# A mixer's output projection in plain float32, in place of three products of split halves

## The chip, the core and the metric

The kernel runs on one core of one Trainium2 chip. The metric is the device time of one execution in microseconds (us); lower is better. Four engines compute: TensorE (PE; its weight loads are listed apart as PEld), VectorE (DVE), ScalarE (ACT) and GpSimd (POOL). SyncE (SP) issues nearly all transfers, in the order of its program, into one queue that 16 DMA engines serve.

## What is computed

One layer: an attention and pooling mixer, and behind it a mixture of 32 experts of which every token takes 4. The weights of the experts are 402 MB of the kernel's 456 MB of transfers. The change is in the last product of the mixer. Cut to what matters:

```python
merged = g_attn * (attn @ w_br_attn) + g_pool * (pool @ w_br_pool)   # 256 x 1024
y = merged @ w_out[l]                                                # 1024 x 1024
x = x + gate1 * rmsnorm(y, post1_g[l])
h = rmsnorm(x, pre2_g[l]) * (1.0 + scale2) + shift2
y = moe(h, router_w[l], router_b[l], w_gu[l], b_gu[l], w_dn[l], b_dn[l])
x = x + gate2 * rmsnorm(y, post2_g[l])
```

## The kernel before

Every engine has a program of its own, written out by hand; semaphores tie them together, and nothing is reordered. The engines' programs around the change run as follows.

**Weights of the mixer** come in 46 units of 1 MB (`MIX_UNITS`) into a ring of 7 slots (`RING`). The last are br_pool 2 (slot 6) and w_out 0 to 3 (slots 0 to 3); ada 2.6 and 2.7 lie in slots 4 and 5. SP issues unit u once unit u-7 is released (`released`).

**Split units.** w_in and w_out are multiplied as three products of halves. ACT copies half a unit to `w_hi` as fp32r (`split_hi`, L1019), DVE writes what is left of it to `w_lo` (`split_lo`, L1276), and PE multiplies hi by hi, hi by lo and lo by hi (`project_split`, L453 to L455; L556 to L558 for w_in). The activations are split alike, into `act_hi` (L1102) and `act_lo` (L1282). A split unit is released to SP once DVE has made its second `w_lo`, thus before PE has used it. Three pairs of halves lie in SBUF; PE gives one back with `pair_used`. br_attn (L653) and br_pool (L666) are multiplied in plain float32, straight from the ring.

**w_out on PE.** `turn_merged(0)` transposes half of `merged` (L679) into two PSUM banks; `project_split` 0 follows, then `turn_merged(1)`, `project_split` 1, `ada_summed(2, 6)` (L483) and `spread_over(1, 4)` (L509), then 2 and 3. A unit holds 2 of the 8 blocks of 128 rows, and a block is multiplied into 4 quarters of the result (two token tiles t by two halves h of 512 columns): 8 steps a unit, 32 in all, three products each. Behind each of the 8 steps of unit 2 and the first four of unit 3 stands one small product (`in_third`, `in_fourth`: L490 and the router's constant part, L696), 12 in all. Behind the fifth step of unit 3 stands the router's bias (L719), then come the last three steps and `spread_over(2, 6)`.

**What follows on the other engines.** ACT squares each finished quarter (L972). DVE waits for L719, copies the logits' constant part, scales the router's weights, builds a diagonal (L1399), multiplies the four quarters by the gain (L1426) and adds them to x (L1439). PE then transposes x (L732), multiplies by the router's weights (L742, L748), and after top-4 on DVE the experts begin: gate and up products at L831, down at L860, the sum over tokens at L812 and L1564.

**Weights of the experts.** One expert has four transfers of 2 MB for w_gu (into `pairs`, L345) and two of 2 MB for w_dn (L350). The four buffers of w_gu, pairs 0 to 3, lie over the mixer's ring: pair 2 over slots 4 and 5, pair 0 over slots 0 and 1, pair 1 over slots 2 and 3, and pair 3 over slot 6 and `act_hi`. Expert 0 takes them in the order 2, 0, 1, 3 (`GU_ORDER`). SP issues: w_dn of expert 1 first half; pair 2; pair 0 (waits for w_out 0 and 1 to be released); w_dn of expert 1 second half (waits for `ada_done`); pair 1 (waits for w_out 2 and 3); pair 3 (waits until PE has used all split halves); w_dn of expert 0 twice. Then SP waits for `base_ready`, the order of the experts that DVE writes after routing, and issues the w_gu of the next expert at L378, each MB as PE gives its buffer back.

Of the kernel before, what the change touches and what calls it, by code (L numbers as in the profile page):

```python
# [79 lines left out]

SPLIT_UNITS = [u for u, (name, _) in enumerate(MIX_UNITS) if name in ("w_in", "w_out")]
PARTS, PART_W, PAIRS = 2 * len(SPLIT_UNITS), SLOT_W // 2, 3
# [9 lines left out]
def build(nc, x, c, ada_w, ada_b, pre1_g, post1_g, pre2_g, post2_g, w_in, pool_w, pool_b, pool_scale,  # L92
# [8 lines left out]
    with ctx:  # L101
        def sb(name, shape, dt=f32):
            return ctx.enter_context(nc.sbuf_tensor(name, shape, dt))
# [5 lines left out]
        with nc.sbuf_tensor("ring", [P, RING, SLOT_W], f32) as ring, \  # L109
# [4 lines left out]
            pass  # L114
        pairs = sb("pairs", [P, UNITS // 2, 2 * SLOT_W])
        const = sb("const", [P, CONST_W])
        rows = sb("rows", [N_ROWS, P])
# [52 lines left out]
        def col(name, a=0, b=None):  # L170
# [69 lines left out]
                 "a_masked", "o_done", "attnT_ready", "mix_done", "mixT_ready", "pool_done", "even_done",  # L240
                 "poolT_ready", "brA_done", "brA_ready", "brP_done", "brP_ready", "m_turned",
                 "diag_ready", "spread_done", "spread_ready", "x1_ready",
# [189 lines left out]
        def _(pe):  # L432
# [5 lines left out]
            def parts_of(name, i):  # L438

                p0 = 2 * SPLIT_UNITS.index(unit_of(name, i))  # L440
                for p in (p0, p0 + 1):
                    pe.wait_ge(lo_ready, p + 1)
                    yield p % 2, w_hi[:, p % PAIRS, :], w_lo[:, p % PAIRS, :]

            def project_split(name, i, bank, n_k, between=None):


                for half, whi, wlo in parts_of(name, i):
                    kk = 2 * i + half
                    for t, h in ((0, 0), (0, 1), (1, 0), (1, 1)):  # L450
                        at, ws = slice(t * P, (t + 1) * P), slice(h * BANK, (h + 1) * BANK)
                        o = ps[:, bank + 2 * t + h, :]
                        mm(o, act_hi[:, kk, at], whi[:, ws], start=(kk == 0), stop=False)  # L453
                        mm(o, act_hi[:, kk, at], wlo[:, ws], start=False, stop=False)
                        last = mm(o, act_lo[:, kk, at], whi[:, ws], start=False, stop=(kk == n_k - 1))  # L455
                        if kk == n_k - 1 and (t, h) != (1, 1):
                            last.then_inc(s["y_done"], 1)
                        if (t, h) == (1, 1):
                            last.then_inc(pair_used, 1)
                        if between is not None:  # L460
                            between(4 * half + 2 * t + h)

            def in_pairs(two, i):
# [220 lines left out]
            pe.wait_ge(s["brA_ready"], 4)  # L684
            pe.wait_ge(act_lo_ready, 5)
            project_split("w_out", 0, 0, DB)
            turn_merged(1)
            pe.wait_ge(act_lo_ready, 6)
            project_split("w_out", 1, 0, DB)
            ada_summed(2, 6)  # L690
            pe.wait_ge(act_lo_ready, 7)
            spread_over(1, 4)
# [28 lines left out]

            project_split("w_out", 2, 0, DB, in_third)
            pe.wait_ge(act_lo_ready, 8)
            project_split("w_out", 3, 0, DB, in_fourth)
            spread_over(2, 6)
# [199 lines left out]
        def _(act):  # L925
# [172 lines left out]
            gate_block(6)  # L1098
            split_hi(28, 29, 30)
            for n in range(4):  # L1100
                act.wait_ge(s["m_turned"], n + 1)
                A(act_hi[:, 2 * n:2 * n + 2, :], ps[:, m_bank[n], :].rearrange("p (b t) -> p b t", t=SEQ), ACT.Copy)\  # L1102
                    .then_inc(act_hi_ready, 1)
            split_hi(31, 32, 33)
            act.wait_ge(s["ada_done"], 2)
            deal(nc.scalar.copy, 0, 6)
            act.wait_ge(s["spread_done"], 1)
            A(spread[:, :].rearrange("p (h n) -> p h n", h=2), ps[:, 4:6, :], ACT.Copy).then_inc(s["spread_ready"], 1)
            split_hi(34, 35)
            load_table(ACT.Sqrt)  # L1110
# [96 lines left out]
        def _(dve):  # L1207
# [71 lines left out]
            def act_lo_from(n, src, a, b):  # L1279

                dve.wait_ge(act_hi_ready, n)
                V.tensor_tensor(act_lo[:, a:b, :], src, act_hi[:, a:b, :].bitcast(f32), ALU.subtract)\  # L1282
                    .then_inc(act_lo_ready, 1)
# [89 lines left out]
            ada(15)  # L1373
            split_lo(28)

# [7 lines left out]

            def merged_lo(n):

                dve.wait_ge(s["m_turned"], n + 1)
                act_lo_from(5 + n, ps[:, m_bank[n], :].rearrange("p (b t) -> p b t", t=SEQ), 2 * n, 2 * n + 2)

            gated(0, 0)
            gated(1, 0)  # L1390
            gated(0, 1)
            merged_lo(0)
            gated(1, 1)
            split_lo(29)
            merged_lo(1)
            split_lo(30)

# [3 lines left out]

            merged_lo(2)
            split_lo(31)
            merged_lo(3)
            diagonal(1)
            split_lo(32, 33)
            dve.wait_ge(s["spread_done"], 1)
# [3 lines left out]
            link(factor(3, 5 * DB, "post2_g", 0.0))  # L1411
            split_lo(34, 35)
            dve.wait_ge(s["logit0_done"], 1)
# [335 lines left out]
```

## Time and profile before

| | us |
|---|---|
| median of 3 runs | 1144.58 (1143.36 to 1144.66) |
| the profiled execution, its own time | 1145.77 |
| its span (first to last instruction) | 1144.0 |
| PE busy | 971.0 |
| DVE busy | 399.9 |
| ACT busy | 188.2 |
| moved by DMA, mean over the span | 456.10 MB at 399 GB/s |

The profiled execution took 1.8 us more than its span and 1.2 us more than the median. A time in the rows below is one of its span. A float32 product shows as two records (the count behind the x), an fp32r product as one; the end of a record is modelled, so the distance between starts tells what a product costs.

### The profile page before, as it was taken

Reading aid. Unit: us, or ns where it says so; the run is one execution under the profiler, and the core shown is the slowest. Engines: PE = TensorE matmul, PEld = TensorE weight load, DVE = VectorE, ACT = ScalarE, POOL = GpSimd, SP = SyncE. Lnnn points to the kernel's source line nnn. Section 1 sums busy time; section 2 is a strip of 40 time slices with the busy share of each in tenths; the row PEclk is TensorE's granted clock in tenths of the full one; section 3 lists DMA queues with packets and bytes.
Section 4 is the critical chain, followed back from the end, with each engine's and each line's share of the span. In section 5 each row is a group of like instructions: output and inputs, shape, how many; then the busy total and the mean of one; then the engine's idle time right before and its main releaser. Section 6 shows DMA issues by size and latency. Waiting matters only on the chain.

```text
span 1144.0 us, 16505 instructions
## 1 busy us (share of the span) xinstructions
PE 971.0 (85%) x6289; PEld 363.8 (32%) x6290; DVE 399.9 (35%) x680; ACT 188.2 (16%) x310; POOL 9.4 (1%) x14
## 2 busy tenths in 40 slices
PE   5999999998797979696978789998878788888785
PEld 2877547432232222121212223232222222222221
DVE  0776584732222222222222222223222222222225
ACT  2685114311000000000010100100000000000002
POOL 0001000000000000000000000000000000000000
PEclk9999999999899989999999999999999999989998
DMA  9997497899999999999999998999999999999995
GB/s 376 386 347 284 175 353 278 331 427 430 430 426 429 429 430 429 431 429 430 428 430 429 431 430 351 400 429 430 429 430 428 431 428 430 430 430 427 431 428 220
DMA packets 44176, 456.10 MB, mean 399 GB/s; under 512 B 4662, under 2 KB 5658, under 8 KB 15962
## 3 DMA queue, kind: packets, MB, share of 16 engines
q1 hardware_dynamic: 42240, 453.13, 94.8%
q10 hardware_dynamic: 1914, 2.67, 0.7%
q8 instruction: 15, 0.25, 0.1%
q14 instruction: 7, 0.06, 0.0%
HBM read 454.73 MB, written 1.05 MB: 398 GB/s over the span
## 4 chain that ended last, share of the span: by engine, by line
DMA 56%; PE 35%; DVE 4%; ACT 3%; issue 2%; ACTq 0%; SPq 0%; DVEq 0%
DMA pairs<-in_w_gu 52%; PE ps L831 13%; PE ps L812 6%; DMA hv<-in_w_dn 3%; PE ps L860 3%; PE ps L666 2%; PE ps L556 1%; PE ps L558 1%; PE ps L557 1%; PE ps L638 1%; DMA ring<-in_ada_w 1%; PE ps L453 1%; ACT w_hi L1019 1%; PE ps L653 1%; DMA rows<-in_pool_scale 1%
## 5 line engine op out<-in xcount | busy, mean ns | idle before, releaser
L831 PE MATMUL ps<-pairs,area 128*32 128x512 f32 x3136 | 394.9, 639 | 111.0 <-DMA pairs<-in_w_gu 111.0
L1564 DVE TENSOR_TENSOR merged<-merged,ps 128x2048 f32<-128x2048 f32 x33 | 75.5, 2288 | 563.2 <-PE ps L812 563.2
L831 PEld LDWEIGHTS ps<-pairs,area 128*32 128x32 f32 x3136 | 94.4, 111 | 400.3 <-issue 302.6
L860 PE MATMUL ps<-pairs,areas 128*64 128x512 f32 (+1 forms) x544 | 113.6, 595 | 4.8 <-ACT areas L1160 4.8
L1156 ACT ACTIVATE area<-area 128x512 f32<-128x512 f32 x33 | 20.8, 630 | 579.3 <-DVE area L1538 579.3
L812 PE MATMUL ps<-ye,areas 64*128 64x512 f32 x272 | 76.6, 686 | 0.7 <-ACT ye L1164 0.7
L771 PE MATMUL ps<-x_sb,area 128*64 128x512 f32 x272 | 65.9, 605 | 1.1 <-DVE area L1513 0.3
L860 PEld LDWEIGHTS ps<-pairs,areas 128*64 128x64 f32 (+1 forms) x544 | 36.1, 133 | 70.4 <-issue 69.6
L1276 DVE TENSOR_TENSOR w_lo<-ring,w_hi 128x1024 fp32r<-128x1024 f32 x36 | 44.6, 1252 | 31.4 <-ACT w_hi L1019 31.3
L1164 ACT ACTIVATE ye<-ps 128x512 f32<-128x512 f32 x33 | 19.7, 597 | 190.3 <-PE ps L860 190.3
L1019 ACT ACTIVATE w_hi<-ring 128x1024 fp32r<-128x1024 f32 x36 | 37.4, 1056 | 71.1 <-DMA ring<-in_w_out 32.3
L812 PEld LDWEIGHTS ps<-ye,areas 64*128 64x128 f32 x272 | 26.2, 208 | 53.3 <-issue 51.7
L1538 DVE TENSOR_SCALAR area<-ps 128x512 f32<-128x512 f32 x33 | 22.8, 691 | 51.3 <-PE ps L831 51.0
L556 PE MATMUL ps<-w_hi,act_hi 128*128 128x512 f32 x96 | 38.1, 397 | 0.9 <-DVE w_lo L1276 0.9
L860 PE MATMUL ps<-hv,areas 128*32 128x512 f32 (+1 forms) x256 | 32.4, 596 | 6.9 <-DMA hv<-in_w_dn 6.9
L1554 DVE TENSOR_TENSOR area<-ps,fac 128x256 f32<-128x256 f32 x68 | 28.6, 421 | 26.8 <-PE ps L800 26.8
L557 PE MATMUL ps<-w_lo,act_hi 128*128 128x512 f32 x96 | 37.4, 390 | 0.0
L558 PE MATMUL ps<-w_hi,act_lo 128*128 128x512 f32 x96 | 37.4, 390 | 0.0
L860 PE MATMUL ps<-areas 128*32 128x512 f32 (+1 forms) x256 | 32.5, 598 | 4.5 <-ACT areas L1160 4.5
L1544 DVE SCALAR_TENSOR_TENSOR area<-area 128x512 f32<-128x512 f32 x33 | 35.9, 1087 | 1.1
L844 PE MATMUL ps<-const,area 128*128 128x128 f32 x132 | 21.7, 287 | 15.9 <-DVE area L1544 15.9
L771 PEld LDWEIGHTS ps<-x_sb,area 128*64 128x64 f32 x272 | 16.6, 136 | 50.3 <-issue 33.9
(244 smaller groups left out, 774.7 us busy)
## 6 DMA issues: line engine op xcount, KB each, us to landing
pairs<-in_w_gu SPq DMA_DIRECT2D x124, 2048.0 KB, 24.4
pairs<-in_w_dn SPq DMA_DIRECT2D x32, 2048.0 KB, 30.4
areas<-in_w_dn SPq DMA_DIRECT2D x16, 2048.0 KB, 28.1
hv<-in_w_dn SPq DMA_DIRECT2D x16, 2048.0 KB, 32.3
ring<-in_ada_w SPq DMA_DIRECT2D x24, 1024.0 KB, 8.0
ring<-in_w_in SPq DMA_DIRECT2D x14, 1024.0 KB, 10.9
pairs<-in_w_gu SPq DMA_DIRECT2D x8, 1024.0 KB, 11.7
ring<-in_w_out SPq DMA_DIRECT2D x4, 1024.0 KB, 8.4
```

The lines of the kernel that those rows point to most:

```text
L556: mm(o, act_hi[:, kk, at], whi[:, ws], start=(kk == 0), stop=False)
L557: mm(o, act_hi[:, kk, at], wlo[:, ws], start=False, stop=False)
L558: last = mm(o, act_lo[:, kk, at], whi[:, ws], start=False, stop=(kk == DB - 1))
L771: last = mm(ps[CAP * h:CAP * h + CAP, GATHER, :], pick[:, t, :], x_sb[:, t, h * BANK:(h + 1) * BANK], start=(t == 0), stop=(t == TT - 1))
L812: last = mm(ps[:, TURN + 2 * t + h, :], pickT[CAP * h:CAP * h + CAP, t * P:(t + 1) * P], ye[CAP * h:CAP * h + CAP, :], start=True, stop=True)
L831: last = mm(hidden(q, c), xg[:, kk % 4, rows_at:rows_at + PART], both(unit, q), start=False, stop=(kk == GU_UNITS - 1), skip_group_check=True)
L860: last = mm(ps[at:at + PART * parts, DOWN, :], lhs, unit[:, ws], start=(u == 0 and (r == 0 or parts == 1)), stop=(u == DN_UNITS - 1 and (r ...
L1019: A(w_hi[:, p % PAIRS, :], raw, ACT.Copy).then_inc(hi_ready, 1)
L1276: V.tensor_tensor(w_lo[:, p % PAIRS, :], part_of(p)[1], w_hi[:, p % PAIRS, :].bitcast(f32), ALU.subtract).then_inc(lo_ready, 1)
L1544: V.scalar_tensor_tensor(out=act_sb.rearrange("s (i x) -> s x i", i=2), in0=u_clip.rearrange("s (x i) -> s x i", i=2), scalar=1.0, in1=g_a ...
L1554: V.tensor_tensor(xg_m[:, :, own], ps[:, XTURN, :].rearrange("p (j s) -> p j s", s=P)[:, :, own], over(fac[:, 2, 4 * h:4 * h + 4], CAP), A ...
L1564: V.tensor_tensor(yacc[:, :, :], yacc[:, :, :], ps[:, TURN:8, :].rearrange("p (t h) n -> p t (h n)", t=TT), ALU.add)\
```

## The change

w_out is no longer among the split units (`PARTS`, the number of halves, falls from 36 to 28). `project` multiplies each of the 32 steps in one float32 product, from the ring slot (moving) and `act_out` (stationary). `act_out` is the transposed `merged` in float32, which ACT copies once from PSUM; it lies where `act_hi` lay. The eight `split_hi`, the eight `split_lo` and the four subtractions `merged_lo` go. A unit of w_out now counts as used, and is released to SP, when PE has finished its 8 products (`unit_used`). The extra `act.wait_ge(pair_used, PARTS)` stands behind work that has used all halves of w_in.

```diff
-SPLIT_UNITS = [u for u, (name, _) in enumerate(MIX_UNITS) if name in ("w_in", "w_out")]
+SPLIT_UNITS = [u for u, (name, _) in enumerate(MIX_UNITS) if name == "w_in"]
...
+        at = RING * SLOT_W
+        act_out = pairs[:, :, :].rearrange("p u n -> p (u n)")[:, at:at + DB * SEQ].rearrange("p (b t) -> p b t", t=SEQ)
...
-            def project_split(name, i, bank, n_k, between=None):
-
-
-                for half, whi, wlo in parts_of(name, i):
+            def project(i, between=None):
+
+                u = unit_of("w_out", i)
+                arrived(u)
+                w = slot_of(u).rearrange("p (k n) -> p k n", n=D)
+                pe.wait_ge(s["mT_ready"], i + 1)
+                for half in range(2):
                     kk = 2 * i + half
                     for t, h in ((0, 0), (0, 1), (1, 0), (1, 1)):
-                        at, ws = slice(t * P, (t + 1) * P), slice(h * BANK, (h + 1) * BANK)
-                        o = ps[:, bank + 2 * t + h, :]
-                        mm(o, act_hi[:, kk, at], whi[:, ws], start=(kk == 0), stop=False)
-                        mm(o, act_hi[:, kk, at], wlo[:, ws], start=False, stop=False)
-                        last = mm(o, act_lo[:, kk, at], whi[:, ws], start=False, stop=(kk == n_k - 1))
-                        if kk == n_k - 1 and (t, h) != (1, 1):
+                        last = mm(ps[:, 2 * t + h, :], act_out[:, kk, t * P:(t + 1) * P],
+                                  w[:, half, h * BANK:(h + 1) * BANK], start=(kk == 0), stop=(kk == DB - 1))
+                        if kk == DB - 1 and (t, h) != (1, 1):
                             last.then_inc(s["y_done"], 1)
-                        if (t, h) == (1, 1):
-                            last.then_inc(pair_used, 1)
                         if between is not None:
                             between(4 * half + 2 * t + h)
+                last.then_inc(unit_used, 1)
...
-            split_hi(28, 29, 30)
+            act.wait_ge(pair_used, PARTS)
             for n in range(4):
                 act.wait_ge(s["m_turned"], n + 1)
-                A(act_hi[:, 2 * n:2 * n + 2, :], ps[:, m_bank[n], :].rearrange("p (b t) -> p b t", t=SEQ), ACT.Copy)\
-                    .then_inc(act_hi_ready, 1)
-            split_hi(31, 32, 33)
+                A(act_out[:, 2 * n:2 * n + 2, :], ps[:, m_bank[n], :].rearrange("p (b t) -> p b t", t=SEQ), ACT.Copy)\
+                    .then_inc(s["mT_ready"], 1)
```

**PE where w_out begins.** Before, from the last unit of br_pool to the first of the 32 steps:

```order
L666 MATMUL ps<-ring,areas 128x512 [waits unit_in6]
L666 MATMUL ps<-ring,areas 128x512 x7
L679 MATMUL ps<-const,merged 128x128 [waits brP_ready]
L679 MATMUL ps<-const,merged 128x128 x7
L453 MATMUL ps<-w_hi,act_hi 128x512 [waits lo_ready,act_lo_ready,brA_ready]
L454 MATMUL ps<-w_lo,act_hi 128x512
L455 MATMUL ps<-w_hi,act_lo 128x512
```

Now, to the second half of `merged`; L456 is the product of `project`, L667 and L680 are the lines 666 and 679 of before:

```order
L667 MATMUL ps<-ring,areas 128x512 [waits unit_in6]
L667 MATMUL ps<-ring,areas 128x512 x7
L680 MATMUL ps<-const,merged 128x128 [waits brP_ready]
L680 MATMUL ps<-const,merged 128x128 x7
L456 MATMUL ps<-ring,pairs 128x512 [waits mT_ready,unit_in0,brA_ready]
L456 MATMUL ps<-ring,pairs 128x512 x7
L680 MATMUL ps<-const,merged 128x128 [waits brP_ready]
```

Eight products of one kind stand where 24 of three kinds stood, and the first waits for ACT's copy (`mT_ready`) and the loaded unit, no longer for DVE.

**DVE from the last gated quarter to the diagonal.** Before (L1276 is `split_lo`, L1282 the subtraction for `act_lo`, L1399 the diagonal):

```order
L1282 TENSOR_TENSOR act_lo<-ps,act_hi 128x512 [waits act_hi_ready,m_turned]
L1379 TENSOR_TENSOR areas<-ps,area 128x512 [waits unit_used]
L1382 TENSOR_TENSOR merged<-merged,areas 128x512 [waits dve_step]
L1276 TENSOR_TENSOR w_lo<-ring,w_hi 128x1024 [waits hi_ready]
L1282 TENSOR_TENSOR act_lo<-ps,act_hi 128x512 [waits act_hi_ready,m_turned]
L1276 TENSOR_TENSOR w_lo<-ring,w_hi 128x1024 [waits hi_ready]
L1282 TENSOR_TENSOR act_lo<-ps,act_hi 128x512 [waits act_hi_ready,m_turned]
L1276 TENSOR_TENSOR w_lo<-ring,w_hi 128x1024 [waits hi_ready]
L1282 TENSOR_TENSOR act_lo<-ps,act_hi 128x512 [waits act_hi_ready,m_turned]
L1399 TENSOR_TENSOR areas<-const,fac 128x1024
```

Now:

```order
L1377 TENSOR_TENSOR merged<-merged,areas 128x512 [waits dve_step]
L1374 TENSOR_TENSOR areas<-ps,area 128x512 [waits unit_used]
L1377 TENSOR_TENSOR merged<-merged,areas 128x512 [waits dve_step]
L1385 TENSOR_TENSOR areas<-const,fac 128x1024
L1390 COPY areas<-mod 128x1024 [waits spread_done]
```

DVE reaches the diagonal right behind the gated quarters.

**SP's transfers behind the mixer.** Before, from pair 2 to the wait for the order of the experts:

```order
L345 DMA pairs<-in_w_gu 128x4096 [waits ada_added]
L345 DMA pairs<-in_w_gu 128x4096 [waits lo_ready]
L350 DMA hv<-in_w_dn 128x4096 [waits ada_done]
L345 DMA pairs<-in_w_gu 128x4096 [waits lo_ready]
L345 DMA pairs<-in_w_gu 128x4096 [waits pair_used,unit_used]
L350 DMA pairs<-in_w_dn 128x4096 x2
L374 TENSOR_LOAD base [waits base_ready]
```

Now:

```order
L347 DMA pairs<-in_w_gu 128x4096 [waits ada_added]
L347 DMA pairs<-in_w_gu 128x4096 [waits unit_used]
L352 DMA hv<-in_w_dn 128x4096 [waits ada_done]
L347 DMA pairs<-in_w_gu 128x4096 [waits unit_used]
L347 DMA pairs<-in_w_gu 128x4096 [waits pair_used,unit_used]
L352 DMA pairs<-in_w_dn 128x4096 x2
L376 TENSOR_LOAD base [waits base_ready]
```

The order is the same; pairs 0 and 1 wait for PE's products of w_out where they waited for DVE's halves.

## Rows read from the trace of the kernel before

**Rows 1.** The page, shares of the chain that ended last, by engine.

```profile
DMA 56%; PE 35%; DVE 4%; ACT 3%; issue 2%; ACTq 0%; SPq 0%; DVEq 0%
```

**Rows 2.** Chain of waits in order of time: start us, us, what.

```profile
197.62 1.28 DVE area L1426 x2
...
201.36 1.52 PE ps L732 x8
...
217.15 4.71 PE ps L831 x40
...
245.89 5.58 PE ps L831 x48
251.63 20.61 DMA pairs<-in_w_gu
```

**Rows 3.** PE's timeline: start us, us, line, form, count, idle before and its releaser.

```profile
168.19 0.47 PE L453 MATMUL ps<-w_hi,act_hi 128*128 128x512 f32 x1 [1.09 <-issue]
...
168.96 0.40 PE L453 MATMUL ps<-w_hi,act_hi 128*128 128x512 f32 x1
...
173.76 1.03 PE L679 MATMUL ps<-const,merged 128*128 128x128 f32 x8
174.55 0.48 PE L453 MATMUL ps<-w_hi,act_hi 128*128 128x512 f32 x1
...
177.14 0.39 PE L455 MATMUL ps<-w_hi,act_lo 128*128 128x512 f32 x1
177.74 0.50 PE L453 MATMUL ps<-w_hi,act_hi 128*128 128x512 f32 x1 [0.21 <-DVE w_lo L1276]
...
180.73 1.06 PE L483 MATMUL ps<-hv,const 128*32 128x512 f32 x8
...
190.80 0.47 PE L453 MATMUL ps<-w_hi,act_hi 128*128 128x512 f32 x1
...
191.72 0.47 PE L453 MATMUL ps<-w_hi,act_hi 128*128 128x512 f32 x1
...
195.36 0.40 PE L719 MATMUL ps<-rb_sb,const 1*128 1x32 f32 x2
...
197.64 0.39 PE L455 MATMUL ps<-w_hi,act_lo 128*128 128x512 f32 x1
...
201.36 3.51 PE L732 MATMUL ps<-const,x_sb 128*128 128x128 f32 x16 [1.61 <-DVE x_sb L1439]
```

**Rows 4.** br_pool's line 666: durations in ns (least, median, most), first and last start.

```profile
L666 PEld LDWEIGHTS ps<-ring,areas x48: 190/190/190, 144.5 to 164.7; 128*128 128x128 f32 x48
L666 PE MATMUL ps<-ring,areas x48: 592/592/592, 145.0 to 165.1; 128*128 128x512 f32 x48
```

**Rows 5.** ACT's and DVE's timelines around the copies, and ACT's last square.

```profile
166.70 1.08 ACT L1102 ACTIVATE act_hi<-ps 128x512 fp32r<-128x512 f32 x2 [4.04 <-PE ps L679]
```

```profile
167.40 0.69 DVE L1282 TENSOR_TENSOR act_lo<-ps,act_hi 128x512 fp32r<-128x512 f32 x1
```

```profile
199.12 0.58 ACT L972 ACTIVATE areas<-ps 128x512 f32<-128x512 f32 x1
```

**Rows 6.** SP's timeline of transfers issued.

```profile
190.35 8.09 SPq L345 DMA_DIRECT2D pairs<-in_w_gu  x2
198.49 0.90 SPq L350 DMA_DIRECT2D pairs<-in_w_dn  x2
219.14 7.90 SPq L378 DMA_DIRECT2D pairs<-in_w_gu  x8
```

**Rows 7.** Stretches: busy us of PE, PEld, DVE, ACT, POOL, PEclk, DMA share, GB/s.

```profile
202.50:205.90 3.40, 3.39 (x35) 2.68 (x37) 3.08 (x7) 2.55 (x10) 0.00 (x0) 0.50 0.98 419
205.90:214.50 8.60, 8.21 (x66) 4.17 (x58) 6.82 (x42) 4.98 (x9) 0.00 (x0) 1.00 1.00 428
214.60:220.40 5.80, 5.08 (x50) 2.29 (x54) 3.54 (x18) 0.38 (x1) 0.00 (x0) 1.00 0.07 14
220.50:251.60 31.10, 30.43 (x242) 9.07 (x234) 10.89 (x19) 2.70 (x5) 0.00 (x0) 1.00 1.01 420
```

More of the change, by code:

```diff
@@ L240, in build @@
                  "a_masked", "o_done", "attnT_ready", "mix_done", "mixT_ready", "pool_done", "even_done",
-                 "poolT_ready", "brA_done", "brA_ready", "brP_done", "brP_ready", "m_turned",
+                 "poolT_ready", "brA_done", "brA_ready", "brP_done", "brP_ready", "m_turned", "mT_ready",
                  "diag_ready", "spread_done", "spread_ready", "x1_ready",
@@ L684, in _ @@
             pe.wait_ge(s["brA_ready"], 4)
-            pe.wait_ge(act_lo_ready, 5)
-            project_split("w_out", 0, 0, DB)
+            project(0)
             turn_merged(1)
-            pe.wait_ge(act_lo_ready, 6)
-            project_split("w_out", 1, 0, DB)
+            project(1)
             ada_summed(2, 6)
-            pe.wait_ge(act_lo_ready, 7)
+            pe.wait_ge(s["mT_ready"], 3)
             spread_over(1, 4)
@@ L720, in in_fourth @@
                         .then_inc(s["logit0_done"], 1)
-            project_split("w_out", 2, 0, DB, in_third)
-            pe.wait_ge(act_lo_ready, 8)
-            project_split("w_out", 3, 0, DB, in_fourth)
+            project(2, in_third)
+            project(3, in_fourth)
             spread_over(2, 6)
@@ L1108, in _ @@
             A(spread[:, :].rearrange("p (h n) -> p h n", h=2), ps[:, 4:6, :], ACT.Copy).then_inc(s["spread_ready"], 1)
-            split_hi(34, 35)
             load_table(ACT.Sqrt)
@@ L1373, in _ @@
             ada(15)
-            split_lo(28)
             def gated(t, h):
@@ L1382, in gated @@
                 V.tensor_tensor(half, half, prod[:, t, :], ALU.add).then_inc(s["brP_ready"], 1)
-            def merged_lo(n):
-                dve.wait_ge(s["m_turned"], n + 1)
-                act_lo_from(5 + n, ps[:, m_bank[n], :].rearrange("p (b t) -> p b t", t=SEQ), 2 * n, 2 * n + 2)
             gated(0, 0)
@@ L1391, in _ @@
             gated(0, 1)
-            merged_lo(0)
             gated(1, 1)
-            split_lo(29)
-            merged_lo(1)
-            split_lo(30)
             def diagonal(f):
@@ L1400, in diagonal @@
                     .then_inc(s["diag_ready"], 1)
-            merged_lo(2)
-            split_lo(31)
-            merged_lo(3)
             diagonal(1)
-            split_lo(32, 33)
             dve.wait_ge(s["spread_done"], 1)
@@ L1411, in _ @@
             link(factor(3, 5 * DB, "post2_g", 0.0))
-            split_lo(34, 35)
             dve.wait_ge(s["logit0_done"], 1)
```

## The prediction, made before the changed kernel ran

> **What bounds the kernel now.** I read the page's chain first: DMA holds 56% of it and PE 35% [rows 1]. Taken alone, that says that PE's work in the mixer is cheap to change. The shares are an average over two stages, though, so I followed the chain in order of time. It is on DMA for long stretches only from 251.63 us on; ahead of that it runs through the mixer and the router and reaches the first product of the experts, on PE, at 217.15 [rows 2]. The stretches show why DMA can't run ahead of this. All buffers are full at 214.5, and the queue moves 14 GB/s until 220.4 and then 420 GB/s without a pause [rows 7]. What starts it again is the transfer issued at 219.14 [rows 6], which needs the order of the experts and PE's first use of a buffer. So the whole stream of expert weights hangs on the moment at which routing ends, and a microsecond more or less before it should move the end of the kernel by a microsecond. DMA's idle 5.8 us ahead of the restart is slack for transfers that come before it, and for nothing else.
>
> The part that changes lies on this chain: PE runs from 168.19 to the bias product L719 at 195.36 with hardly a gap [rows 3]. L719 is the anchor for what comes after: DVE waits for it, and its row of work leads to L1426 at 197.62 and to the transposes of x at 201.36 [rows 2, 3]. I therefore ask when L719 starts in the changed kernel.
>
> **The price of a step.** Seven steps of three fp32r products lie between 168.96 and 173.76: 4.80 / 7 = 0.686 us each, 0.229 a product [rows 3]. The new step is one float32 product of exactly br_pool's form, 128x512 moving from the ring against 128x128 stationary. Its 48 records, two a product, start from 144.98 to 165.1 (the row rounds the first to 145.0): 20.1 / 47 = 0.428 a record, 0.856 a step [rows 4]. The new step costs 0.170 us more, although it takes the place of three. By these rows a float32 product costs as much as 0.856 / 0.229 = 3.7 fp32r products, and only three are saved.
>
> **The parts on PE's path.**
> - Start. Before, the first step waited for ACT's copy and then DVE's subtraction of it, 167.40 + 0.69 = 168.09, and began at 168.19. Now it waits for ACT's first copy alone: the two copies start at 166.70 and take 1.08 together, so the first ends at about 167.3, and PE should begin at 167.4 [rows 3, 5]. **-0.8 us.**
> - Units 0 and 1: 16 steps by 0.170, **+2.7 us.**
> - The wait for DVE's `w_lo` in unit 1 goes. The step before it ends 0.23 after 177.14, thus at 177.37, and the next starts at 177.74 [rows 3]. **-0.4 us.**
> - The turn of the second half of `merged` (173.76 to 174.55), `ada_summed` and `spread_over` stay as they are. What they wait for comes earlier or in time: DVE's diagonal stands right behind the gated quarters now, and ACT has nothing between its copies.
> - Steps before L719 in units 2 and 3: 8 + 5 = 13 by 0.170, **+2.2 us.**
> - The 12 small products between them. With one of them a step takes 191.72 - 190.80 = 0.92 us, thus 0.92 - 0.686 = 0.234 for the small product [rows 3]. The trace shows none between float32 steps. Lower bound: a transpose, also a full 128-column load and a short product, takes (174.55 - 173.76) / 8 = 0.10 [rows 3]; that would save 12 x 0.134 = 1.6 us. Upper bound: its two records each have a load as long as those of rows 4, 0.19, and both stand bare: 0.38, or +1.8 us over 12. I take the value of the same instruction at the same place, 0.234: **0.**
> - The last three steps behind L719: +0.5 us on PE, hidden. They end at L719 + 0.33 + 3 x 0.856 = +2.9, or +3.1 with a product's modelled tail. ACT's square of the last quarter starts at 199.12, +3.76 behind L719, and the transposes of x at +6.0, after 1.61 us in which PE waited for DVE [rows 3, 5]. The cover is 0.7 us; were it gone, the 0.5 would be paid.
>
> Sum: -0.8 + 2.7 - 0.4 + 2.2 = **+3.7 us** at L719 and, through unchanged work, at the restart of the stream.
>
> **The parts off the path.** Eight copies on ACT, eight subtractions of weights and four of activations on DVE go; apart from the two waits already counted PE did not wait for them, so their 20 us or so of engine time bring nothing. Pairs 0 and 1 are released later, by PE. Pair 0 moves from about 178 to 182 us, with the second half of expert 1's w_dn behind it, and the queue empties again before pair 1. Pair 1 matters more: it goes from 190.35 [rows 6] to the end of w_out, L719 + 3.1, about 202. The four transfers pair 1, pair 3 and w_dn of expert 0, 8.39 MB, then stand in one row. Before, the last three flowed until 214.5, 16 us behind their issue at 198.4 to 199.4 [rows 6, 7]. Now: issue at L719 + 3.1, 1.3 us until data flows (219.14 to 220.4), and 8.39 MB at 428 GB/s, 19.6 us: the queue is empty at L719 + 24.0. The restart is due at L719 + 220.4 - 195.36 = +25.0. **Cost 0, with 1.0 us of cover.** The buffers that expert 0 needs (pair 1 in its middle, w_dn at its end) have landed long before in either case.
>
> **A rule against this sum.** PE's loads are 0.19 us each, and loads of full 128-row weights start while the product before them runs: in br_pool the last load starts at 164.7, and its product, the last, at 165.1, with no break in the spacing of 0.428 [rows 4]. The Trainium skill, "TensorE: Matmul & The Clock Gate", Part 3, says that a weight load overlaps a running matmul only when it goes to another row group. By that rule loads would be bare here, the spacing would be load plus stream, and fewer loads would make the change a gain. The trace does not agree. I keep it below as a rival, with its price from rows.
>
> **Rivals.**
> 1. *Same.* The small products get cheap between steps of one format (down to -1.6 us), or the stretch at half clock shrinks: from 202.5 to 205.9 the granted clock is 0.50, that is 1.2 of 2.4 GHz, right behind PE's wait of 1.61 us for x [rows 3, 7]. With the later end of w_out that wait gets shorter by 0.5. At full clock the 3.4 us of work would save at most 1.7, half of it likely, since DVE paces the transposes. Shift: 3.7 - 1.6 to 3.7 - 1.6 - 0.9, +1.2 to +2.1 us; middle 1146.3. For it: the half-clock stretch follows on PE's idle time. Against: 0.234 was measured on the same instruction. Chance 0.15.
> 2. *Faster: the loads are partly bare.* A step before has 3 loads of 0.19, now 2. If each avoided load had stood on PE's path, 32 x 0.19 = 6.1 us would go: 3.7 - 6.1 = -2.4, 1142.2. It decides from 3.7 / 32 = 0.12 us of each load, and only beyond 0.19 would it be measured as faster. Against it: 0.229 a product leaves no room for 0.19 of load beside a stream of 512 columns, and the 0.856 of rows 4 has its loads in it. Chance 0.04.
> 3. *Slower still: the bunched transfers set the restart.* If 8.39 MB flow at 380 GB/s instead of 428, as a queue of mixed transfers might, they take 22.1 us, 2.5 more, of which 1.0 is covered: +5.2, 1149.8. The same place would hold a bare load at the small products (+1.8). Chance 0.08.
> 4. *Same: the shift is absorbed later.* This needs idle DMA after 220.5. There is none to 251.6 (420 GB/s, share 1.01) [rows 7]. Chance 0.03.
>
> **How the numbers follow.** The profiled execution's own time is 1145.77; with +3.7 it would be 1149.5. It is 1.2 above the median of the runs, and a comparison uses medians, so I forecast 1144.58 + 3.7 = **1148.3 us**, chance 0.70. A measurement of this kernel tells about 0.2%, 2.3 us, from no change. Slower by more than that: the forecast and rival 3, 0.78. Within it: rivals 1 and 4, 0.18. Faster: rival 2, 0.04. Range: downwards the bound of the small products (3.7 - 1.6) and half a microsecond of clock, 1146.1; upwards their other bound, 3.7 + 1.8, with a little of rival 3, 1150.2. That leaves out rival 2 and the ends of 1 and 3.
>
> **What would show it.** In the changed profile: 32 float32 products at L456 with a spacing of 0.856; the first at 167.4; L719's successor at about 199.1; the first product of the experts at 220.9; the restart of the stream at about 224 after at most 1 us of idle DMA, with a continuous queue since 203; then the same intervals to the end. Wrong would be a spacing in w_out below 0.8 us, a restart less than 24 us behind L719's successor, or a shift at 217 us that is not found at the end.

## The result, and the profile after

| | before | changed |
|---|---|---|
| median, us | 1144.49 (1143.36 to 1145.08, 6 runs) | 1149.69 (1149.02 to 1151.87, 6 runs) |
| ratio, 95% interval | | 1.0046 [1.0036, 1.0056] |
| the profiled execution's span, us | 1144.0 | 1150.0 |

The changed kernel is slower by 5.2 us. The forecast was 3.7.

The page of the changed kernel, the shares of its chain, which answer to [rows 1]: two points have gone from DMA to PE.

```profile
DMA 54%; PE 37%; DVE 4%; ACT 2%; issue 2%; ACTq 0%; SPq 0%; DVEq 0%
```

PE's timeline of the changed kernel through w_out, which answers to [rows 3] (start us, us, line, form, count, idle before). L456 is the new product, L491 and L695 are small ones, L718 is the bias product that was L719:

```profile
145.60 20.76 PE L667 MATMUL ps<-ring,areas 128*128 128x512 f32 x48
166.62 1.09 PE L680 MATMUL ps<-const,merged 128*128 128x128 f32 x8 [0.26 <-DVE merged L1377]
168.12 7.10 PE L456 MATMUL ps<-ring,pairs 128*128 128x512 f32 x16 [0.40 <-ACT pairs L1100]
175.06 1.04 PE L680 MATMUL ps<-const,merged 128*128 128x128 f32 x8
175.93 7.03 PE L456 MATMUL ps<-ring,pairs 128*128 128x512 f32 x16
182.89 1.07 PE L484 MATMUL ps<-hv,const 128*32 128x512 f32 x8
...
189.95 1.10 PE L456 MATMUL ps<-ring,pairs 128*128 128x512 f32 x2
190.90 0.30 PE L695 MATMUL ps<-rw_sb,areas 128*128 128x32 f32 x2
191.03 1.10 PE L456 MATMUL ps<-ring,pairs 128*128 128x512 f32 x2
...
199.64 0.40 PE L718 MATMUL ps<-rb_sb,const 1*128 1x32 f32 x2
...
205.71 2.93 PE L730 MATMUL ps<-const,x_sb 128*128 128x128 f32 x16 [1.18 <-DVE x_sb L1420]
```

br_pool already begins 0.62 us later than in the profile of before (145.60 against 144.98), in code that the change does not touch. So I count from there. The bias product then comes after 199.64 - 145.60 = 54.04 us, where it came after 195.36 - 144.98 = 50.38 [rows 3, 4]: **+3.66**. Eight steps take 175.06 - 168.12 = 6.94, a step with a small product 191.03 - 189.95 = 1.08.

SP's transfers, which answer to [rows 6]; the first row is pairs 1 and 3:

```profile
202.90 0.80 SPq L347 DMA_DIRECT2D pairs<-in_w_gu  x2
203.75 1.20 SPq L352 DMA_DIRECT2D pairs<-in_w_dn  x2
223.18 9.41 SPq L380 DMA_DIRECT2D pairs<-in_w_gu  x8
```

The chain at the experts, which answers to [rows 2]:

```profile
221.18 6.24 PE ps L829 x40
...
253.59 19.68 DMA pairs<-in_w_gu
```

The experts begin 221.18 - 145.60 = 75.58 us behind br_pool, against 217.15 - 144.98 = 72.17: **+3.41**. The bias product's 3.66 lost 0.25 on the way. But the first 40 records of expert 0 then take 6.24 us, not 4.71, and SP gives out its eight transfers over 9.41 us, not 7.90. The stretch there has half the clock (columns as in [rows 7]):

```profile
221.00:224.40 3.40, 3.37 (x19) 0.77 (x20) 1.98 (x10) 0.25 (x1) 0.00 (x0) 0.51 0.94 390
```

The half-clock stretch of before, at 202.5, is absent: from 202.50 to 206.00 the changed kernel has 1.00. In this profile such a stretch falls not on the transposes of x, where DVE set the pace, but on products whose pace PE alone sets.

### The profile page after: what moved, and what is told of

Same layout as the page of the kernel before. It is cut to its first block, busy times and chain, and to the rows that moved or that the text cites. A ratio compares the mean times of both kernels' runs of the same rounds, so it can differ in the third digit from the quotient of the medians.

```text
span 1150.0 us, 16415 instructions
## 1 busy us (share of the span) xinstructions
PE 982.3 (85%) x6257; PEld 359.0 (31%) x6258; DVE 387.8 (34%) x668; ACT 180.4 (16%) x302; POOL 9.4 (1%) x14
## 4 chain that ended last, share of the span: by engine, by line
DMA 54%; PE 37%; DVE 4%; ACT 2%; issue 2%; ACTq 0%; SPq 0%; DVEq 0%
DMA pairs<-in_w_gu 50%; PE ps L829 15%; PE ps L810 6%; PE ps L858 3%; DMA hv<-in_w_dn 3%; PE ps L456 2%; PE ps L667 2%; PE ps L557 1%; PE ps L559 1%; PE ps L558 1%; PE ps L639 1%; DMA ring<-in_ada_w 1%; PE ps L504 1%; PE ps L654 1%; DVE area L1525 1%
## 5 line engine op out<-in xcount | busy, mean ns | idle before, releaser
L829 PE MATMUL ps<-pairs,area 128*32 128x512 f32 x3136 | 400.1, 648 | 106.9 <-DMA pairs<-in_w_gu 106.9
L1545 DVE TENSOR_TENSOR merged<-merged,ps 128x2048 f32<-128x2048 f32 x33 | 75.5, 2288 | 568.1 <-PE ps L810 568.1
L1272 DVE TENSOR_TENSOR w_lo<-ring,w_hi 128x1024 fp32r<-128x1024 f32 x28 | 34.9, 1261 | 27.7 <-ACT w_hi L1017 27.7
L1017 ACT ACTIVATE w_hi<-ring 128x1024 fp32r<-128x1024 f32 x28 | 29.2, 1057 | 37.4 <-PE ps L559 17.6
```

Source lines behind the costliest of these rows:

```text
L829: last = mm(hidden(q, c), xg[:, kk % 4, rows_at:rows_at + PART], both(unit, q), start=False, stop=(kk == GU_UNITS - 1), skip_group_check=True)
L1017: A(w_hi[:, p % PAIRS, :], raw, ACT.Copy).then_inc(hi_ready, 1)
L1272: V.tensor_tensor(w_lo[:, p % PAIRS, :], part_of(p)[1], w_hi[:, p % PAIRS, :].bitcast(f32), ALU.subtract).then_inc(lo_ready, 1)
L1545: V.tensor_tensor(yacc[:, :, :], yacc[:, :, :], ps[:, TURN:8, :].rearrange("p (t h) n -> p t (h n)", t=TT), ALU.add)\
```

## The experiments

**Theory A, steps and clock.** The steps cost PE what was worked out, and the shift at the experts is 3.4 us in every execution. What is above it comes from where half-clock stretches fall. **Theory B, transfers.** The late release of w_out's slots puts four transfers behind it in one row, and this costs the other 1.5 us.

### The changed kernel a second and a third time, and before again

No edit in the three kernels.

> The changed kernel once more, unchanged, for a second profile and more runs. Theory A (steps and clock): the bias product behind w_out starts 3.7 us later than before, counted from the start of br_pool, in every execution; the rest of the +5.2 us hangs on where the half-clock stretch falls. In this second profile the stretch behind the routing may lie elsewhere, and then expert 0's first 40 records at L829 take 4.7 us and not 6.2, and the shift at expert 0's down products is about 4 us. Theory B (transfers): the extra 1.5 us come from the four bunched transfers and are there wherever the stretch lies. Time 1149 to 1150.5.

> The changed kernel a third time, for the distribution of its times beside the one of before. The two intervals 54.05 and 75.58 us as in the other profiles. Median 5 us over before if the further 1.5 us are systematic; 3.7 if they were chance.

> The kernel before once more, unchanged, on the same chip as the next one, for a further profile. Both theories: from br_pool's first product to the router's bias product 50.4 us, to the first product of the experts 72.2. If half-clock stretches make the spread between executions, its end differs from the other profile's by a microsecond or two while these intervals do not.

Measured: 1149.58 us (ratio to before 1.0041 [1.0026, 1.0056]), 1150.55 (1.0044 [1.0029, 1.0059]), and 1144.96 for before (1.0000 [0.9989, 1.0010]). The slowdown of about 5 us is systematic. PE's timelines at the experts, of the second profile of the changed kernel:

```profile
144.72 20.76 PE L667 MATMUL ps<-ring,areas 128*128 128x512 f32 x48
...
198.77 0.40 PE L718 MATMUL ps<-rb_sb,const 1*128 1x32 f32 x2
...
220.30 4.71 PE L829 MATMUL ps<-pairs,area 128*32 128x512 f32 x40
```

of the third:

```profile
144.35 20.76 PE L667 MATMUL ps<-ring,areas 128*128 128x512 f32 x48
...
198.40 0.40 PE L718 MATMUL ps<-rb_sb,const 1*128 1x32 f32 x2
...
219.93 6.28 PE L829 MATMUL ps<-pairs,area 128*32 128x512 f32 x40
```

and of before:

```profile
144.56 20.76 PE L666 MATMUL ps<-ring,areas 128*128 128x512 f32 x48
...
194.91 0.40 PE L719 MATMUL ps<-rb_sb,const 1*128 1x32 f32 x2
216.38 4.71 PE L831 MATMUL ps<-pairs,area 128*32 128x512 f32 x40
```

A third point lies further on. As the experts finish, DVE adds their results to the sum over tokens (L1564, in the changed kernel L1545), 33 additions in all. The seventh is used here, since before's two profiles agree on it to 0.1 us. It stands in the profile of before, of before again, and in the first, second and third profile of the changed kernel at:

```profile
378.92 2.29 DVE L1564 TENSOR_TENSOR merged<-merged,ps 128x2048 f32<-128x2048 f32 x1 [20.26 <-PE ps L812]
378.61 2.29 DVE L1564 TENSOR_TENSOR merged<-merged,ps 128x2048 f32<-128x2048 f32 x1 [20.27 <-PE ps L812]
384.78 2.29 DVE L1545 TENSOR_TENSOR merged<-merged,ps 128x2048 f32<-128x2048 f32 x1 [20.23 <-PE ps L810]
383.40 2.29 DVE L1545 TENSOR_TENSOR merged<-merged,ps 128x2048 f32<-128x2048 f32 x1 [20.48 <-PE ps L810]
383.39 2.29 DVE L1545 TENSOR_TENSOR merged<-merged,ps 128x2048 f32<-128x2048 f32 x1 [20.25 <-PE ps L810]
```

All worked out from such rows and the spans, the first two and the fourth column counted from the start of br_pool:

| profile | to bias product | to experts | first 40 records | to 7th addition | 19th to 22nd addition | experts to end of span |
|---|---|---|---|---|---|---|
| before | 50.38 | 72.17 | 4.71 | 233.94 | 72.50 | 926.9 |
| before, again | 50.35 | 71.82 | 4.71 | 234.05 | 70.74 | 925.9 |
| changed | 54.04 | 75.58 | 6.24 | 239.18 | 72.75 | 928.8 |
| changed, second | 54.05 | 75.58 | 4.71 | 238.68 | 70.71 | 926.1 |
| changed, third | 54.05 | 75.58 | 6.28 | 239.04 | 72.98 | 929.2 |

The interval to the bias product repeats to 0.03 us, +3.66 to +3.70. That to the experts is +3.4 to +3.8, since before's own two differ by 0.35. At the seventh addition the shift has grown to +4.7 in the second profile, and to +5.2 and +5.0 in the first and third; at the 19th it is +4.6, +5.2 and +5.2. So two things stand between the 3.6 us at the experts and the 5.2 us of the median. In the second profile 1.1 us are lost although its first records are fast. The two profiles with slow first records lose 0.4 to 0.5 more.

The clock of the stretch differs between these profiles, first the second, then the third:

```profile
221.00:224.40 3.40, 3.40 (x36) 0.89 (x28) 1.13 (x8) 0.00 (x0) 0.00 (x0) 1.00 0.88 347
```

```profile
221.00:224.40 3.40, 3.40 (x25) 0.74 (x20) 0.76 (x4) 0.00 (x0) 0.00 (x0) 0.66 0.81 313
```

(In the third profile the slow part begins nearer 220, so this window holds only some of it.) The records themselves take 1.55 us longer in it, but 0.4 to 0.5 us of that are left at the seventh addition.

The two profiles with slow first records also end about 3 us later than the second (last column). Only 0.4 to 0.5 of this is there at the seventh addition. Some 2 us arise between the 19th and the 22nd, where the kernel before loses them too, in a profile with fast first records; here are these two additions in the profile of before, then in that of before again:

```profile
724.58 2.29 DVE L1564 TENSOR_TENSOR merged<-merged,ps 128x2048 f32<-128x2048 f32 x1 [12.27 <-PE ps L812]
797.08 2.29 DVE L1564 TENSOR_TENSOR merged<-merged,ps 128x2048 f32<-128x2048 f32 x1 [15.86 <-PE ps L812]
```

```profile
724.07 2.29 DVE L1564 TENSOR_TENSOR merged<-merged,ps 128x2048 f32<-128x2048 f32 x1 [12.28 <-PE ps L812]
794.81 2.29 DVE L1564 TENSOR_TENSOR merged<-merged,ps 128x2048 f32<-128x2048 f32 x1 [15.51 <-PE ps L812]
```

Of the fourteen profiles of all kernels, nine take 72.3 to 73.0 us between these additions and five 70.5 to 70.7, some of either kernel in both groups. What decides it was not worked out.

### The transfers as late as in the changed kernel, in the kernel before

```diff
             first_gate_up(0)
+            sp.wait_ge(pair_used, PARTS - 4)
             first_gate_up(1)
             sp.wait_ge(s["ada_done"], 2)
             down(1, 1, 1)
+            sp.wait_ge(pair_used, PARTS)
             first_gate_up(2)
```

> The kernel before, with the transfers issued as late as in the changed one: pair 0 waits until PE has used unit 1 of w_out, pair 1 until PE has used unit 3; the products stay three a step. Theory A: no cost, since the four transfers behind w_out (8.39 MB, 19.6 us) end about 1 us ahead of the restart: 1144.5, within 0.5 us. Theory B: the bunching costs the 1.5 us by itself: 1146.

Measured: 1144.65 us, ratio 1.0004 [0.9994, 1.0014]. The bias product comes 50.32 us behind br_pool and the experts 72.18, as before. The seventh addition stands at 233.98 behind br_pool, where before has 233.94 and 234.05. So late transfers cost nothing here. But this kernel leaves them more room than the changed one: the restart is issued 219.11 - 197.98 = 21.1 us behind pair 1, in the changed kernel 223.18 - 202.90 = 20.3. Theory B is refuted for 21.1 us of room, not for 20.3.

### Still later transfers in the changed kernel

```diff
             down(1, 1, 1)
+            sp.wait_ge(s["x1_ready"], 1)
             first_gate_up(2)
```

> The changed kernel with pair 1 (and all that is queued behind it) held back until the first quarter of x1 is written, about 2.7 us later. It measures the cover that the transfers had. Theory A: about 1 us of cover, so the restart moves by about 1.7 us: 1151.4. Theory B (transfers already set the restart): the full 2.7: 1152.4. More cover than worked out: 1149.7.

Measured: 1151.06 us, against 1149.58 for the unedited kernel on the same chip, +1.5. SP's timeline:

```profile
205.09 0.80 SPq L347 DMA_DIRECT2D pairs<-in_w_gu  x2
205.95 1.26 SPq L352 DMA_DIRECT2D pairs<-in_w_dn  x2
222.56 7.91 SPq L381 DMA_DIRECT2D pairs<-in_w_gu  x8
```

Behind br_pool's start (145.01) pair 1 goes out at 60.1 us, where the second profile of the changed kernel has 202.02 - 144.72 = 57.3: 2.8 later. The stream's restart shows in the stretch from 223 to 225, first in that second profile, then with the later transfers:

```profile
223.00:225.00 2.00, 2.00 (x22) 0.45 (x14) 0.00 (x0) 0.00 (x0) 0.00 (x0) 1.00 0.73 254
```

```profile
223.00:225.00 2.00, 2.00 (x24) 0.39 (x12) 0.00 (x0) 0.00 (x0) 0.00 (x0) 1.00 0.99 426
```

In the changed kernel DMA still runs short for a moment before the restart (254 GB/s). With 2.8 us more it does not; the queue has become the bound. By the medians 1.5 of the 2.8 us came through. By the traces it was 2.3, since the seventh addition moves from 238.68 to 386.02 - 145.01 = 241.01. So the cover that was left in the changed kernel was 0.5 to 1.3 us; 1.0 was worked out.

### A fourth product a step, in the kernel before

```diff
                         mm(o, act_hi[:, kk, at], wlo[:, ws], start=False, stop=False)
+                        mm(o, act_lo[:, kk, at], wlo[:, ws], start=False, stop=False)
                         last = mm(o, act_lo[:, kk, at], whi[:, ws], start=False, stop=(kk == n_k - 1))
```

> The kernel before with a fourth product a step, lo by lo: 32 more fp32r products, loads and releases as before. Theory A: 0.229 us a product, 29 of the 32 ahead of the bias product, of which the one wait for the second half's w_lo (0.4) hides some: +6.6 less up to 0.4, passed on in full: 1150.7 to 1151.1, give or take 1 for the clock. If the stream of transfers had slack behind the restart the shift would be smaller at the end than at the first product of the experts.

Measured: 1151.39 us, ratio 1.0054 [1.0040, 1.0069], +6.2 by the ratio and +7.1 by the medians. In its profile the bias product is at 201.92 - 145.54 = 56.38 behind br_pool, +6.0, and the experts at 223.38 - 145.54 = 77.84, +5.7. PE time added to w_out comes through almost whole. The seventh addition is +5.8: in this kernel, whose pair 1 goes out early as in before, nothing is lost between the experts and that point, where the changed kernel lost 1.1 us and more. The first records are fast in its profile (4.73 us).

### Plain float32 for two units of four

The first kernel has units 0 and 1 plain, the second units 2 and 3. Both keep both `project_split` and `project`:

```diff
-            pe.wait_ge(act_lo_ready, 5)
-            project_split("w_out", 0, 0, DB)
+            project(0)
             turn_merged(1)
-            pe.wait_ge(act_lo_ready, 6)
-            project_split("w_out", 1, 0, DB)
+            project(1)
```

```diff
-            project_split("w_out", 2, 0, DB, in_third)
-            pe.wait_ge(act_lo_ready, 8)
-            project_split("w_out", 3, 0, DB, in_fourth)
+            project(2, in_third)
+            project(3, in_fourth)
```

> Plain float32 for units 0 and 1 of w_out alone; units 2 and 3 stay three products of halves. Theory A (steps, plus half-clock stretches that fall on PE's path when its timing changes): 16 steps by 0.17, less the earlier start (0.8) and the wait (0.4): the bias product +1.5 us, the median 1145.9 to 1147.4 with up to 1.5 of clock. Theory B (the late release of units 2 and 3 is what costs): nothing beyond +1.5, since these are released early again.

> Plain float32 for units 2 and 3 alone; units 0 and 1 stay split. Theory A: 13 steps by 0.17 ahead of the bias product, +2.2 us there, and the sum of this kernel's and plain_first's shifts at the bias product is the whole change's 3.7; median 1146.5 to 1148. A float32 step with a small product behind it should take 1.08 us as in the whole change. Theory B: +2.2 and the late release of pair 1, 1.5 more, in every profile.

Measured: 1147.20 us, ratio 1.0009 [1.0000, 1.0017], and 1149.69 us, ratio 1.0029 [1.0017, 1.0042], where before had 1145.37 on that chip. PE's timelines, units 0 and 1 plain:

```profile
145.26 20.76 PE L685 MATMUL ps<-ring,areas 128*128 128x512 f32 x48
...
197.18 0.40 PE L736 MATMUL ps<-rb_sb,const 1*128 1x32 f32 x2
```

and units 2 and 3 plain:

```profile
147.14 20.76 PE L685 MATMUL ps<-ring,areas 128*128 128x512 f32 x48
...
189.92 1.10 PE L474 MATMUL ps<-ring,pairs 128*128 128x512 f32 x2
...
191.00 1.10 PE L474 MATMUL ps<-ring,pairs 128*128 128x512 f32 x2
...
199.61 0.40 PE L738 MATMUL ps<-rb_sb,const 1*128 1x32 f32 x2
```

The bias product comes at 51.92 and 52.47: +1.54 (forecast 1.5) and +2.09 (forecast 2.2). Together 3.63, the 3.66 of the whole change. The prices add up, and each part of the sum has its own measurement. The two kernels differ in what follows. The first, which releases pair 1 early, shows +1.0 by the ratio; it has +1.6 at the experts and +1.7 at the seventh addition. The second, which releases it late, shows +3.3 by the ratio, over 1 us more than its 2.1; it has +2.2 at the experts and +3.3 at the seventh addition, with fast first records (4.71 us). Its profile lost 2 us ahead of br_pool (147.14), where the clock is half for 6.8 us from 29 us on; the intervals leave that out.

### Three idle products more on PE

```diff
             spread_over(2, 6)
+            mm(ps[:, 5, :], ident, const[:, CONSTS["band0"][0]:CONSTS["band0"][0] + BANK], start=True, stop=True)
...
             gather(0)
+            keep_busy(1, 7, 256)
...
             biases()
+            keep_busy(1, 7, P)
             pe.wait_ge(s["nchunk_ready"], 3)
```

`keep_busy` was given a width for these kernels (256 columns, then P). Nobody reads what the added products write, so only their time counts.

> The kernel before with three idle products more on PE, in places where it waits: one of 512 columns ahead of the transposes of x, one of 256 and one of 128 in the routing. Nobody reads them. Theory A: the half-clock stretch behind w_out goes (granted clock 1.00 from 195 to 225 us), which gains what it cost there, 0.3 to 0.5 us: 1143.8 to 1144.3. If scatter alone were behind the extra shift: 1144.3.

> The changed kernel with the same three idle products. Theory A: no half-clock stretch between 195 and 230 us, expert 0's first 40 records in 4.7 us in every execution, so the median falls by up to 1.5 us to about 1148.2, the whole change then being near +3.9 over before. If the extra shift had nothing to do with the clock: 1149.6, or a little more for the added products.

Measured: 1144.70 us, ratio 0.9993 [0.9983, 1.0003], and 1150.61, ratio 1.0048 [1.0032, 1.0064]. In the clock the profiles did as Theory A said. From 195 to 225 us the granted clock is 1.00 in both; this is the changed kernel's:

```profile
195.00:225.00 30.00, 28.78 (x188) 14.17 (x186) 19.79 (x80) 12.46 (x34) 0.00 (x0) 1.00 0.72 289
```

The profiled execution of the changed kernel with idle products took 1147.71 us, the fastest of its six, and its span of 1145.9 is 1.9 above that of before (1144.0). Part of that is chance: it takes 70.6 us between the 19th and the 22nd addition, before's profile 72.5. Its seventh addition is at 382.85 - 144.71 = 238.14, still +4.1 with the clock full throughout. The six reach to 1153.19, and their median is no lower than the changed kernel's. The expectation of 1148.2 failed: without the stretch the excess is still there.

### The small products moved behind w_out

```diff
-                if n == 4:
-                    pe.wait_ge(s["spread_ready"], 1)
-                    pe.wait_ge(s["shift_ready"], 1)
-                    pe.wait_ge(router_in, 32)
-                router_constant(n - 4)
...
-            project_split("w_out", 3, 0, DB, in_fourth)
-            spread_over(2, 6)
+            project_split("w_out", 3, 0, DB)
+            router_constants()
...
-            keep_busy(3, GATHER)
+            spread_over(2, 6, diag2)
+            keep_busy(1, GATHER)
...
-            link(V.tensor_tensor(rw_sb[:, :, :], rw_sb[:, :, :], over(fac[:, 2, :], EXPERTS), ALU.mult))
-            diagonal(3)
+            dve.wait_ge(router_in, 32)
+            V.tensor_tensor(rw_scaled[:, :, :], rw_sb[:, :, :], over(fac[:, 2, :], EXPERTS), ALU.mult)
+            diagonal(3, diag2)
```

The logits' constant part is copied between two steps of x1, and GpSimd clears `merged` only after `diag2`, which lies in it, has been read. The second kernel is the changed one with the same edit.

> The kernel before with eight of the twelve small products and the router's bias moved behind the last step of w_out, where PE waits for x; DVE builds the second diagonal early and elsewhere, scales the router's weights into a tile of their own, and so starts on the quarters of y as soon as they are squared; PE spreads the second gain behind the logits. If the path through the last steps of w_out decides as the prediction has it: 8 x 0.234 + 0.33 = 2.2 us earlier at the end of w_out, and about 1.2 more from the diagonal that leaves DVE's row, together 3.4 us at the experts: 1141.0 against 1144.4. If the late end were set by DVE or by transfers instead, it would stay at 1144. This would be the fastest version.

> The same move in the changed kernel. The expert stage should begin 3.4 us earlier than in the changed kernel; but pair 1 is released only at the end of w_out, and its 8.39 MB then end later than the restart would be due (21 us behind the release against 20): the last microsecond of the gain may be lost to the transfers. 1146.2 to 1147.3 against 1149.7, still slower than before.

Measured: **1141.41 us, ratio 0.9966 [0.9952, 0.9979]**, and 1147.08, ratio 1.0018 [1.0009, 1.0028], against 1150.55 for the changed kernel on the same chip. PE's timeline of the first:

```profile
144.70 20.76 PE L668 MATMUL ps<-ring,areas 128*128 128x512 f32 x48
...
195.07 1.87 PE L698 MATMUL ps<-rw_sb,areas 128*128 128x32 f32 x16
196.87 0.40 PE L717 MATMUL ps<-rb_sb,const 1*128 1x32 f32 x2
197.78 3.60 PE L730 MATMUL ps<-const,x_sb 128*128 128x128 f32 x16 [0.50 <-DVE x_sb L1438]
...
213.65 4.76 PE L831 MATMUL ps<-pairs,area 128*32 128x512 f32 x40
```

The experts begin 213.65 - 144.70 = 68.95 us behind br_pool, 3.2 earlier than before, and the median falls by 3.7. The version beats both kernels. How much of this is due to the small products and how much to the diagonal was not separated. In the changed kernel the edit brings the experts to 72.99, 2.6 earlier, and the median down by 3.5. Against the kernel before, it has +1.0 at the experts and +1.8 at the seventh addition.

## Why the prediction was right and where it fell short

**What bounds the kernel.** Right. The mixer's path passes into the stream of weights without slack: w_out's added time reached the end in the changed kernel, in its halves and with a fourth product, and time taken out of the same path came back.

**The price of a step.** Right: 6.94 us for eight steps, in which the first record, behind the wait, is 0.075 longer than the others (667 ns, not 592); (6.94 - 0.075) / 8 = 0.858 a step, 0.856 forecast from br_pool's rows.

**The earlier start.** Forecast -0.8, measured 1.50 us behind the transposes' start against 2.19 (168.19 - 166.00): -0.7. PE still waited 0.40 for ACT's copy.

**The small products.** Forecast unchanged at 0.234, measured 1.08 - 0.858 = 0.22.

**The sum at the bias product.** Forecast +3.7, measured +3.66; and +1.54 and +2.09 for its halves against 1.5 and 2.2.

**The last three steps are hidden.** Right, and with 0.25 us gained on the way to the experts, since the half-clock stretch left the transposes of x (2.93 us, not 3.51 [rows 3]).

**Where it fell short: the transfers.** Forecast was no cost, with 1.0 us of cover, by a queue that would be empty 1.0 us ahead of the restart. Pair 1 went out at 202.90, forecast about 202. Of a delay of 2.8 us 0.5 to 1.3 were covered, so there was some cover. That it makes the cost nothing is the step that fell short. The kernels divide by how their transfers stand (shifts in us against the mean of before's two profiles; the second column is the time from the issue of pair 1 to that of the restart; the last is the ratio times before's median):

| kernel | pair 1 to restart | at the experts | at the 7th addition | lost between | time |
|---|---|---|---|---|---|
| pair 1 early: units 0 and 1 plain | | +1.6 | +1.7 | 0.1 | +1.0 |
| a fourth product | | +5.8 | +5.8 | 0 | +6.2 |
| small products moved, before | | -3.1 | -3.1 | 0 | -3.9 |
| idle products, before | | 0 | +0.2 | 0.2 | -0.8 |
| pair 1 late: late transfers, before | 21.1 | +0.2 | 0 | -0.2 | +0.5 |
| units 2 and 3 plain | 20.5 | +2.2 | +3.3 | 1.1 | +3.3 |
| idle products, changed | 20.5 | +3.8 | +4.1 | 0.3 | +5.5 |
| changed, second profile | 20.3 | +3.6 | +4.7 | 1.1 | +4.7 |
| small products moved, changed | 20.0 | +1.0 | +1.8 | 0.8 | +2.1 |
| still later transfers, changed | 17.5 | +3.6 | +7.0 | 3.4 | +6.3 |

The first 40 records are fast in all of these profiles (4.71 to 4.76 us). Where pair 1 goes out early, or with 21.1 us of room, 0.2 us at most is lost between the experts and the seventh addition. With 20.0 to 20.5 us it is 0.3 to 1.1, and with 17.5 it is 3.4. So in the changed kernel the row of four transfers costs up to 1.1 us that the sum put at nothing. This is read across kernels; no single edit gave the changed kernel its room back, and in which transfers the time goes was not worked out. Rival 3 came about in its effect, 1.1 of its 1.5 us, and not by its condition: it wanted 380 GB/s, and from 206 to 222 us the second profile has 429.

**The clock.** The prediction named the half-clock stretch and gave it one side only, a saving of up to 1.7 us if it shrank. The term of the sum was set at nothing, and the upper end of the range had none for it. In two of three profiles a stretch fell on expert 0's first products, at 1.5 us there and 0.4 to 0.5 at the seventh addition. By the Trainium skill, "TensorE: Matmul & The Clock Gate", Part 1, the chip's observation of activity runs free of the kernel's start, so the same kernel is hit in different places from run to run; the three profiles of the changed kernel agree with that (slow at 221 in the first, full clock there in the second, slow from 220 in the third).

The measured 5.2 us are thus about 3.6 at the experts, up to 1.1 from the transfers, and up to 0.5 from the clock. The range's upper end of 1150.2 held the measured time only by the room left for other things: dearer small products, which did not come, and a little of rival 3. That the time fell inside it was in part luck.

**The rivals.** Loads partly bare: refuted, since eight steps take 6.94 us with their 16 loads of 0.19 in them; the rule of the Trainium skill, "TensorE: Matmul & The Clock Gate", Part 3, on row groups doesn't hold for these products. Absorbed later: refuted. Small products cheaper: 0.22 against 0.234, no more.

**What stays open.** The shares of the transfers and of the clock rest on one profile of most kernels, and in two full-clock profiles of changed kernels the loss to the seventh addition was 1.1 and 0.3 us. The idle products' time (+5.5) is 1.4 above its profile's +4.1, and the other kernels' times lie up to 1.0 us to either side of their shift at the seventh addition. Which executions without a profile are hit by a half-clock stretch, and which lose the 2 us near the 20th addition, was not measured.

## What to carry to other kernels

Three reduced products of halves can beat one plain float32 product on PE even though they need more copies on ACT and DVE: compare start-to-start distances (here 3 x 0.229 against 0.856), and look at which engine the path runs through. Before a fast stage is made faster, look for small instructions that ride on the path only because it was convenient: eight of them and a diagonal, moved to where PE waited anyway, took 3.7 us off the kernel before. When a release comes later, a cover of a microsecond is not yet no cost: compare a point well behind the restart, such as the seventh addition here, and not only the start of the stage. And when an edit shifts work in time, price a half-clock stretch on both sides, by the work that it may land on.

## What the runs showed of the hardware that was not expected

- The intervals between two points on PE's path repeat between executions within 0.03 us (br_pool to the bias product: 54.04, 54.05, 54.05), while the ends of the spans differ by up to 3.6 us (1146.4 to 1150.0). The scatter lies ahead of br_pool, which starts at 144.35 to 145.60, and behind the start of the experts (926.1 to 929.2 us to the end).
- A half-clock stretch of 3.4 us at the start of the experts lengthens the first 40 records from 4.71 to 6.28 us and the release of eight transfers from 7.87 to 9.41 us. At the seventh addition 0.4 to 0.5 us of it are left.
- The kernel before took 72.5 us in one execution and 70.7 in another for the same three additions of experts, the 19th to the 22nd.
- DMA's cover can be measured by holding transfers back: 2.8 us of delay cost 1.5 by the medians and 2.3 by the traces.
